# The last two down weights of a gated MLP are split one block sooner

## The edit

In the loop over the blocks, the number of down weights by which the splits run ahead is one more from block f = 20 on. Before, the split of down 19 stood in block 20, that of down 20 in block 21, and that of down 21 behind `gelu` and `product` of block 21, after the down product 19. After the change, block 20 holds the splits of downs 19 and 20, block 21 that of down 21, and none is left for after the loop.

```diff
         for f in range(NF):
-            spare = f + B_GROUP >= NF
+            spare = (f + B_GROUP >= NF) + (f + DOWN_LAG - 1 >= NF)
             ahead = ("down", f - DOWN_LAG + 1 + spare) if f + 1 >= DOWN_LAG else ("b", f + B_GROUP + 1)
             his, los = split_to(SPLIT.index(SLOTS.index(ahead)) + 1)
             steps += his[:1]
@@
             steps += his[2:] + los[1:]
             if f >= DOWN_LAG:
                 stream()
-        his, los = split_to(len(SPLIT))
         steps += [("gelu", NF - 1), ("product", NF - 1)]
         for f in range(NF - DOWN_LAG, NF):
             stream()
-            steps += his[:1] + los[:1]
-            his, los = his[1:], los[1:]
         assert n == NS
         steps.append(("final",))
```

## What the kernel has to compute

```
D_MODEL = 1024
SEQ = 1024
D_FF = ((8 * D_MODEL // 3 + 255) // 256) * 256      # 2816
CONV_WIDTH = 3
...
        h = rms_norm(x, norm_ffn_g[layer])
        up = h @ w_ffn_up[layer]
        a = causal_depthwise_conv(up[..., :D_FF], ffn_conv_w[layer], ffn_conv_b[layer])
        b = up[..., D_FF:]
        x = x + (jax.nn.gelu(a, approximate=False) * b) @ w_ffn_down[layer]
    return rms_norm(x, norm_final_g)
```

## The kernel as it stood

| what | value |
|---|---|
| median of 3 runs (lowest, highest) | 445.38 us (445.0, 445.99) |
| the profiled execution's own time | 446.5 us |
| span of the profiled execution, core 5, the slowest | 444.5 us |
| spans of the 8 cores | 440.6 to 444.5 us |
| TensorE matmul busy, share of that span | 430.2 us, 97% |
| VectorE busy | 273.5 us, 62% |
| ScalarE busy | 220.9 us, 50% |

### Profiler output for the unedited kernel

One profiled execution on the slowest core, in us unless ns is written; L12 is line 12 of the kernel. 1 busy time (PEld: TensorE's weight loads), 2 busy tenths in 40 slices (PEclk: granted clock), 3 DMA queues, 4 the chain that ended last, 5 costly groups with the idle time before them and its releaser, 6 DMA issues.

```text
span 444.5 us, 7774 instructions; the slowest of 8 cores (440.6 to 444.5 us)
## 1 busy us (share of the span) xinstructions
PE 430.2 (97%) x2974; PEld 389.1 (88%) x2974; DVE 273.5 (62%) x597; ACT 220.9 (50%) x444; POOL 38.2 (9%) x58
## 2 busy tenths in 40 slices
PE   8899999999999999999999989999999999999992
PEld 7689997799977899887999989999999988889981
DVE  2695724574134543355887987864475887787773
ACT  4873422323233231255665665552386766666654
POOL 1005000100000010002222222230000000000001
PEclk9999999999999999999999999999999999999996
DMA  7993040232101100202140089997999999999401
GB/s 187 315 284 118 1 129 14 96 114 76 49 0 49 47 2 1 94 1 95 49 144 1 1 264 306 342 357 220 285 326 319 284 323 331 333 324 323 166 1 47
DMA packets 21477, 71.34 MB, mean 161 GB/s; under 512 B 2424, under 2 KB 3868, under 8 KB 21440
## 3 DMA queue, kind: packets, MB, share of 16 engines
q1 hardware_dynamic: 21152, 70.32, 49.0%
q10 hardware_dynamic: 288, 0.52, 0.3%
HBM read 70.31 MB, written 0.52 MB: 159 GB/s over the span
## 4 chain that ended last, share of the span: by engine, by line
PE 88%; DVE 4%; DMA 4%; ACT 2%; issue 1%; SPq 0%; POOLq 0%; POOL 0%; ACTq 0%; DVEq 0%
PE PS L1394 13%; PE PS L1380 10%; PE PS L1413 10%; PE PS L1439 9%; PE PS L1620 8%; PE PS L1640 7%; PE PS L1677 5%; PE PS L1351 4%; PE PS L1599 3%; PE PS L1481 3%; DMA XT<-in_xt 3%; PE PS L1570 2%; PE PS L1551 2%; PE PS L1584 2%; PE PS L1512 2%; PE PS L1428 2%
## 5 line engine op out<-in xcount | busy, mean ns | idle before, releaser
L1394 PE MATMUL PS<-HT,WA 128*128 128x512 f32 x288 | 70.6, 397 | 0.0
L1394 PEld LDWEIGHTS PS<-HT,WA 128*128 128x128 f32 x288 | 52.9, 188 | 12.8 <-issue 0.7
L1380 PE MATMUL PS<-WA,HT 128*128 128x256 f32 x384 | 47.9, 282 | 0.0
L1413 PE MATMUL PS<-WA,HT 128*128 128x256 f32 x384 | 47.4, 283 | 0.0
L1413 PEld LDWEIGHTS PS<-WA,HT 128*128 128x128 f32 x384 | 46.0, 188 | 0.9 <-issue 0.8
L1380 PEld LDWEIGHTS PS<-WA,HT 128*128 128x128 f32 x384 | 46.4, 188 | 0.5 <-issue 0.4
L1620 PEld LDWEIGHTS PS<-H,RBW 128*128 128x128 f32 x288 | 34.9, 190 | 1.4
L714 ACT ACTIVATE WA<-RA 128x1024 fp32r<-128x1024 f32 x23 | 24.2, 1050 | 23.2 <-DMA RA<-in_weights 12.9
L1620 PE MATMUL PS<-H,RBW 128*128 128x130 f32 x288 | 35.2, 275 | 0.0
L1311 POOL TENSOR_TENSOR WX<-WF,WX 128x260 fp32r<-128x260 f32 x32 | 25.1, 785 | 109.4 <-ACT WF L845 109.4
L943 DVE TENSOR_TENSOR WA<-RA,WA 128x1024 fp32r<-128x1024 f32 x23 | 28.0, 1219 | 4.3 <-ACT WA L714 4.1
(11 more groups left out here) (175 smaller groups left out, 787.2 us busy)
## 6 DMA issues: line engine op xcount, KB each, us to landing
RBW<-in_weights SPq DMA_DIRECT2D x72, 512.0 KB, 8.3
RA<-in_weights SPq DMA_DIRECT2D x48, 512.0 KB, 6.4
XT<-in_xt SPq DMA_DIRECT2D x7, 512.0 KB, 12.3
RA<-in_weights SPq DMA_DIRECT2D x4, 256.0 KB, 9.1
XO<-in_xt SPq DMA_DIRECT2D x1, 520.0 KB, 13.6
BT<-in_rel_win SPq DMA_DIRECT2D x1, 512.0 KB
GF<-in_norm_final_g SPq DMA_DIRECT2D x1, 512.0 KB, 8.0
XT<-in_xt ACTq DMA_DIRECT2D x1, 256.0 KB, 3.2
```

The costliest lines, as they stand in the source:

```text
L1380: last = pe.matmul(PS[:, groups[g][4], part % 2 * 256:(part % 2 + 1) * 256], HT[:, j, 4 * kh + k, part * P:(part + 1) * P], w[:, i, k, :], ...
L1394: last = pe.matmul(bank(groups[g][4]), w[:, i, k, :], HT[:, j, k, c * 512:(c + 1) * 512], start=k == 0 and i == j, stop=k == KT - 1 and i ...
L1413: last = pe.matmul(PS[:, groups[g][4], x * 256:(x + 1) * 256], HT[:, j, 4 * kh + k, kt * P:(kt + 1) * P], w[:, i, k, :], start=kh == 0 and ...
```

## On the chip

About level: a run takes 0.39% less time than it did.

The changed kernel takes 443.98 us (median of 7, 443.7 to 445.16), the kernel before on the same chip 445.94 us (median of 7, 445.0 to 447.37). The ratio is 0.9961, with a 95% interval of 0.9945 to 0.9978: of 445.94 us that is 1.7 us faster, between 1.0 and 2.5.

A forecast was written before the change was run, and what follows sets the result against it. The prediction took the last down's wait for its weight's split (2.02 us of idle TensorE) to bound the end. An earlier start of 1.5 us plus about 0.1 us from the clock made 1.6 us, giving 443.8 us, range 442.5 to 444.8 us.

The forecast's parts named there:

- What bound the end: At the last down product: TensorE stands idle 2.02 us, waiting for its weight's split made behind the last gate's copy.
- What the change costs: In block 20, now holding two splits: one more split costs 0.68 us, so the last gate's copy ends near 434.02.
- The gain on the path: At the last down: it starts near 434.1 against 435.60, 1.5 us off the path, with a gap of about 0.5 us.
- A small term: Between the last gate and the last down: the down starts about 0.05 us after the gate's copy ends.
- The clock: In the last down, 2.79 us at 1.2 GHz on core 5 against 1.65 us on core 0: about 0.1 us more gain.
- The fear: Ahead of downs 18 to 20: pauses bring the low clock, 8.4 against 4.5 us, ending at 447.8 us; slower: 0.03.

## Review

### Why the prediction was right, and where it was off

**What bound the end.** The prediction took the last down product to wait 2.0 us for the split of its weight, done by ScalarE (1.04 us) and VectorE (1.23 us) one after the other behind the last gate's copy. That holds and is the main cause of the gain: with that split alone cut to 64 columns, and the order of the old kernel kept, the wait fell from 2.02 to 0.28 us. The weight itself was there much earlier: the last transfer had ended by 420 us (DMA share on the slowest core 0.25 from 415 to 420 us before and 0.26 after, and 0.00 from 420 to 428 us in both). ScalarE and VectorE take their instructions in the order of the list. By the Trainium skill, "PSUM — Partial Sum Buffer", section "Engine vs sequencer instructions", the queues of ScalarE and VectorE are strictly first in, first out; the traces agree: once the high half of this split stood earlier in the list, ScalarE made it at 427.58 us, 6.2 us ahead of the last down at 433.79.

**What the change costs.** Predicted was 0.68 us for a second split in one block, read from an earlier block that already had two. Measured: the reads of gates 20 and 21 went from 3.32 to 3.99 us apart, so 0.67 us. A low half takes 1.22 us of VectorE, but the product would have waited for GELU meanwhile, so about half of it is hidden. When the split of down 20, the last but one, was cut to 64 columns in the changed kernel, the distance fell back to 3.32 us and the wait ahead of the last down vanished.

**The gain on the path.** Predicted was a start of the last down 1.5 us sooner, behind a rest of about 0.5 us; measured were 1.46 us (6.48 to 5.02 us from the start of downs 18 to 20) and 0.57 us of rest, within 0.03 us on every core. A small term was short: the last down was to start 0.05 us behind the last gate's copy, and in the profile after it starts 0.14 us behind it (433.79 against 433.34 + 0.31). The gain belongs to one half of the change: with down 21's split alone moved the distance was 5.03 us and the kernel took 443.7 us, as fast as with both; with down 20's split alone moved it was 6.67 us and the kernel was not faster (ratio 1.0008, 0.9993 to 1.0023).

**The clock: a term that was probably sized too small.** The prediction gave it 0.1 us, arguing that only some cores pay for the low clock and another core then sets the end. In the profile before, two of the eight cores ran the last down wholly or almost wholly at 1.2 GHz, in 2.74 and 2.79 us instead of about 1.65; with down 20's split alone moved, which leaves a wait of 2.2 us, four of eight did for some or all of it, in up to 2.93 us. In the 40 cores profiled with the wait at 0.65 us or less (the changed kernel, the three variants that shorten the wait, and the old kernel with six more matmuls in it) none did. The mean clocks of whole executions point the same way: a core's mean was 0.994 or less in 48 of 112 readings of the old kernel (14 executions of eight cores), in 4 of 56 of the changed kernel, and in 1 of 56 with down 21's split alone moved.

For the time, one comparison bears on it: on one chip the slowest core's span was 443.6 us on average in 14 executions of the old kernel, and 441.6 us in seven with down 21's split alone moved. Of these 2.0 us the shorter distance is 1.45 (6.48 to 5.03 us), and the clock is the likely cause of the other 0.5 us or so. This fits the measured ratio of that variant (0.995) and, within its interval, that of the change (0.9961, 1.0 to 2.5 us), which by itself would also fit 0.1 us or nothing. But the share is not isolated. In the old kernel the slowest core's span was 443.05 us on average in the six executions where its mean clock was 0.997 or more, and 444.0 us in the eight where it was 0.994 or less; a low mean doesn't say where the clock fell, though. With down 20's split alone moved, the slowest core of the profile (445.3 us, mean clock 0.994) ran its last down at full clock and had lost 1.5 us near 208 us, in an earlier stage. In the changed kernel two slowest cores with a mean of 0.992 and 0.994 took 441.8 and 442.0 us, no longer than most others, and the longest, 443.1 us, had 0.999. Six more matmuls in the wait, the run that was to isolate the share, went with a full clock in the last down on all eight cores, but on another chip, where the old kernel was not profiled; there the slowest core's span was on average 0.1 us shorter. The size of the share stays open.

**What was to come on the other side.** The fear was that the later gate opens pauses ahead of downs 18 to 20. It did not: these 18 matmuls took 4.46 us in one chunk before and after.

### What to carry to other kernels

Where a weight is prepared by engines that also make the activation it meets, put the preparation ahead of the activation in the last iteration too; the tail of a software pipeline, where nothing follows to cover it, pays the whole chain. Place the extra work where the engine waits for another one anyhow, and read its price from an iteration that already holds two of it: 0.67 us here, for 1.22 us of work. Only the piece that stands last has to move, and a TensorE pause next to the end costs more than its length when matmuls after it run at the low clock: on such a core, 1.1 us more here for the last six.

### What the runs showed of the hardware

With a pause of 2.0 to 2.2 us on TensorE, after more than 400 us in which it was 97% busy, the granted clock fell from 2.4 to 1.2 GHz before the end of the last down on 6 of 16 profiled cores: on some cores and not on others of one and the same execution. Of core 1 with down 20's split alone moved, the wait and the last down:

```profile
432.40:434.64 2.24, 0.03 (x1) 0.00 (x0) 1.52 (x2) 2.21 (x2) 0.00 (x0) 0.99 0.00 0
434.64:437.60 2.96, 2.93 (x6) 1.83 (x6) 0.69 (x1) 0.45 (x1) 0.00 (x0) 0.50 0.00 0
```

The clock is at 0.99 through the wait and at 0.50 through the matmuls behind it, so that the wait looks harmless in its own window. The Trainium skill, "TensorE: Matmul & The Clock Gate", section "What's actually happening", has the array's clock at 1.2 GHz when it has been idle and at 2.4 GHz when busy; 0.50 behind the pause and 0.99 to 1.00 ahead of it agree. The other chip also showed a value that is neither: 0.81 from 360 to 420 us, on a core whose TensorE was busy without a break, in a stretch where the slowest core of every other profile stands at 1.00. The difference between chips was larger than anything in this study: the same kernel took 445.94 us on one and 461.96 us on another. What sets the 0.81 there, no run here shows.
